# First norm on the tokens alone, clearing ahead of it, last norm by token tile, and twelve unused transposes on TensorE

### What is the reference?

```python
for i in range(DEPTH):                                  # DEPTH = 2
    h = rms_norm(x, attn_norm[i])
    x = x + mixing_layer(h, ...)                        # dilated + sparse attention
    h = rms_norm(x, ffn_norm[i])
    x = x + hierarchical_moe(h, ...)                    # 16 experts, 2 per token
    gate = sigmoid(rms_norm(x, ple_norm[i]) @ w_ple_gate[i])
    x = x + gate * (p[i] @ w_ple_proj[i])
return rms_norm(x, final_norm)                          # x * rsqrt(mean(x*x) + eps) * gain
```

### Which lines change?

In the first layer the norm waits for `x` only; the wait for `small` moves behind it. ACT does an early Square (it clears `kcbd`, formerly done by DVE) before anything lands, which brings its function table with it. POOL clears all attention tiles of the first layer ahead of its power; in the second layer it clears the keys only once DVE has scaled its tile. TensorE does twelve transposes of the identity into PSUM banks 4 to 7, which nothing reads, after the tables have landed and before the real ones. The last norm is taken apart: after each quarter DVE sums its squares and multiplies it by the gain; after a tile's second half POOL takes the power of that tile alone and DVE scales the tile, except the right half of tile 1, which ACT scales. The store is three transfers instead of two.

```diff
@@ pe_layer
+            if l == 0:
+                pe.wait_ge(s["padded"], 3)
+                for i in range(WARM):                     # WARM = 12
+                    nc.tensor.transpose(ps[:, 4 + i % 4, 0:P], ident, ident)
+            turn(0, xn)
             pe.wait_ge(small_sem, 16 * l + 16)
-            turn(0, xn)
             turned_in(0)
@@ act_layer
-            act.wait_ge(small_sem, 16 * l + 16)
...
             norm(0)
+            act.wait_ge(small_sem, 16 * l + 16)
             evac_turned(0, 0)
@@ pool_layer
             if l:
                 pool.wait_ge(s["ple_x"], cum(l - 1, "ple_x", 4))
-            nc.gpsimd.memset(blk[:], 0.0).then_inc(s["blk_zero"], 1)
-            pool.wait_ge(s["blk_zero"], cum(l, "blk_zero", 1))
-            inverse_rms(0)
-            pool.wait_ge(s["rstd_ready"], cum(l, "rstd_ready", 1))
-            for q in range(2):
...
+                clear_blocks()
+                inverse_rms(0)
+                pool.wait_ge(s["rstd_ready"], cum(l, "rstd_ready", 1))
+                pool.wait_ge(s["xn_dve"], cum(l, "xn_dve", 1))
+                clear_keys()
+            else:
+                clear_blocks()
+                clear_keys()
+                pool.wait_ge(s["zeroed"], cum(l, "zeroed", 4))
+                pool.wait_ge(table_sem, 16)
+                inverse_rms(0)
...
+        def last_norm(dve, t, half):
+
+            V = nc.vector
+            at = slice(half * 512, (half + 1) * 512)
+            V.tensor_tensor_reduce(y[:, at], x[:, t, at], x[:, t, at], 1.0 / D, 0.0, ALU.mult, ALU.add,
+                                   fsq[:, half, t:t + 1]).then_inc(s["fin_half"], 1)
+            if half:
+                dve.wait_ge(s["fin_half"], 2 * half + t + 1)
+                V.tensor_scalar(fms[:, t:t + 1], fsq[:, 1, t:t + 1], fsq[:, 0, t:t + 1], EPS, ALU.add, ALU.add
+                                ).then_inc(s["fin_sum"], 1)
+            if t == 0 and half == 0:
+                dve.wait_ge(fgain_sem, 16)
+            V.tensor_tensor(xn[:, t, at], x[:, t, at], fgain[:, at], ALU.mult).then_inc(s["fin_x"], 1)
+            if half:
+                dve.wait_ge(s["fin_x"], 2 * half + t + 1)
+                dve.wait_ge(s["fin_rstd"], t + 1)
+                n = 512 if t == TT - 1 else D
+                V.tensor_scalar(xn[:, t, 0:n], xn[:, t, 0:n], frstd[:, t:t + 1], None, ALU.mult
+                                ).then_inc(s["fin_dve"], 1)
@@ dve_layer
+            norm(0)
             dve.wait_ge(small_sem, 16 * l + 16)
-            norm(0)
             evac_turned(0, 0)
...
+                if l == DEPTH - 1:
+                    dve.wait_ge(s["ple_x"], cum(l, "ple_x", n + 1))
+                    last_norm(dve, t, half)
@@ sync
-                for t in range(TT):
-                    sp.wait_ge(s["xn_dve"], cum(DEPTH, "xn_dve", t + 1))
-                    sp.dma_start(o[:, t, :], xn[:, t, :]).then_inc(out_sem, 16)
+                sp.wait_ge(s["fin_dve"], 1)
+                sp.dma_start(o[:, 0, :], xn[:, 0, :]).then_inc(out_sem, 16)
+                sp.wait_ge(s["fin_dve"], 2)
+                sp.dma_start(o[:, 1, 0:512], xn[:, 1, 0:512]).then_inc(out_sem, 16)
+                sp.wait_ge(s["fin_act"], 1)
+                sp.dma_start(o[:, 1, 512:D], xn[:, 1, 512:D]).then_inc(out_sem, 16)
@@ scalar
+                act.wait_ge(s["padded"], 2)
+                nc.scalar.activation(kcbd[:].rearrange("p g n -> p (g n)"), vbd[:, 0, 0:P], ACT.Square
+                                     ).then_inc(s["padded"], 1)
...
+                nc.scalar.activation(xn[:, 1, 512:D], xn[:, 1, 512:D], ACT.Copy, scale=frstd[:, 1:2]
+                                     ).then_inc(s["fin_act"], 1)
```

More of the change, by code:

```diff
@@ L32 @@
 PAIRS = NE // 2
+WARM = 12
 EPS = 1e-6
@@ L300, in build_trunk @@
             scattered added
-            ple_q ple_z ple_th ple_x padded""".split()
+            ple_q ple_z ple_th ple_x padded fin_half fin_sum fin_rstd fin_x fin_dve fin_act""".split()
         s = {n: sem("l_" + n) for n in names}
@@ L950, in inverse_rms, with clear_blocks, clear_keys @@
                                         ).then_inc(s["rstd_ready"], 1)
+            def clear_blocks():
+                nc.gpsimd.memset(blk[:], 0.0).then_inc(s["blk_zero"], 1)
+                pool.wait_ge(s["blk_zero"], cum(l, "blk_zero", 1))
+            def clear_keys():
+                for q in range(2):
+                    lo = HD - q * HD
+                    if q:
+                        pool.wait_ge(s["zeroed"], cum(l, "zeroed", 2))
+                    nc.gpsimd.memset(kbz[lo:lo + HD, :, :, q, :], 0.0).then_inc(s["zeroed"], 1)
+                    pool.wait_ge(s["zeroed"], cum(l, "zeroed", 2 * q + 1))
+                    nc.gpsimd.memset(kaz[lo:lo + HD, :, q, :], 0.0).then_inc(s["zeroed"], 1)
             if l:
                 pool.wait_ge(s["ple_x"], cum(l - 1, "ple_x", 4))
-            nc.gpsimd.memset(blk[:], 0.0).then_inc(s["blk_zero"], 1)
-            pool.wait_ge(s["blk_zero"], cum(l, "blk_zero", 1))
-            inverse_rms(0)
-            pool.wait_ge(s["rstd_ready"], cum(l, "rstd_ready", 1))
-            for q in range(2):
[L959 to L964, removed]
+                clear_blocks()
[9 more added lines that the diff above has]
+                inverse_rms(0)
             pool.wait_ge(s["wo_out"], cum(l, "wo_out", 1))
@@ L971, in pool_layer @@
             inverse_rms(2)
+        fsq = work[:, pr_at:pr_at + 2 * TT].rearrange("p (h t) -> p h t", h=2)
+        fms = work[:, pr_at + 2 * TT:pr_at + 3 * TT]
+        frstd = work[:, pr_at + 3 * TT:pr_at + 4 * TT]
+        def last_norm(dve, t, half):
[16 more added lines that the diff above has]
+                                ).then_inc(s["fin_dve"], 1)
         def dve_layer(dve, l, c):
@@ L1097, in evac_out @@
                               ).then_inc(s["oT_dve"], 1)
+            dve.wait_ge(table_sem, 16)
             cost_c = tab[:, C_CC:C_CC + TT * HB * NC].rearrange("p (n c) -> p n c", c=NC)
@@ L1350, in _ @@
                 o = out.rearrange("(t p) d -> p t d", p=P)
-                for t in range(TT):
-                    sp.wait_ge(s["xn_dve"], cum(DEPTH, "xn_dve", t + 1))
-                    sp.dma_start(o[:, t, :], xn[:, t, :]).then_inc(out_sem, 16)
-                sp.wait_ge(out_sem, 16 * TT)
+                sp.wait_ge(s["fin_dve"], 1)
[4 more added lines that the diff above has]
+                sp.dma_start(o[:, 1, 512:D], xn[:, 1, 512:D]).then_inc(out_sem, 16)
+                sp.wait_ge(out_sem, 16 * 3)
             @block.tensor
@@ L1363, in _ @@
             def _(act):
+                act.wait_ge(s["padded"], 2)
+                nc.scalar.activation(kcbd[:].rearrange("p g n -> p (g n)"), vbd[:, 0, 0:P], ACT.Square
+                                     ).then_inc(s["padded"], 1)
                 for l in range(DEPTH):
                     act_layer(act, l)
-                act.wait_ge(s["ple_x"], cum(DEPTH, "ple_x", 0))
-                nc.scalar.activation(xn[:, 1, :], x[:, 1, :], ACT.Square, accum_out=sq[:, 1:2]
-                                     ).then_inc(s["sq_act"], 1)
+                act.wait_ge(s["fin_x"], 4)
+                act.wait_ge(s["fin_rstd"], TT)
+                nc.scalar.activation(xn[:, 1, 512:D], xn[:, 1, 512:D], ACT.Copy, scale=frstd[:, 1:2]
+                                     ).then_inc(s["fin_act"], 1)
             @block.gpsimd
             def _(pool):
-                pool.wait_ge(table_sem, 16)
                 for l in range(DEPTH):
                     pool_layer(pool, l)
-                pool.wait_ge(s["ms_ready"], cum(DEPTH, "ms_ready", 1))
-                nc.gpsimd.tensor_tensor(rstd[:], sq[:], tab[:, C_POW:C_POW + TT], ALU.pow
-                                        ).then_inc(s["rstd_ready"], 1)
+                for t in range(TT):
+                    pool.wait_ge(s["fin_sum"], t + 1)
+                    nc.gpsimd.tensor_tensor(frstd[:, t:t + 1], fms[:, t:t + 1], tab[:, C_POW:C_POW + 1], ALU.pow
+                                            ).then_inc(s["fin_rstd"], 1)
             @block.vector
@@ L1383, in _ @@
                 V.memset(vbd[:], 0.0).then_inc(s["padded"], 1)
-                V.memset(kcbd[:], 0.0).then_inc(s["padded"], 1)
-                dve.wait_ge(s["padded"], 3)
-                dve.wait_ge(table_sem, 16)
+                dve.wait_ge(s["padded"], 2)
                 c = Chain(dve, s["chain_dve"])
@@ L1389, in _ @@
                     dve_layer(dve, l, c)
[L1390 to L1400, removed]
 def kernel(x, p, attn_norm, w_in, w_out, w_cmp_k1, w_cmp_k2, w_cmp_v1, w_cmp_v2, cmp_pos,
```

### What did one profiled run look like?

How to read it: one execution, slowest core, us unless ns; L and a number is a source line. 1 busy time by engine, 2 the same in 40 slices (tenths; PEclk the granted TensorE clock), 3 DMA queues, 4 the chain that set the end, 5 groups by cost and what they waited for, 6 DMA issues and landing times.

```text
span 931.8 us, 10893 instructions
## 1 busy us (share of the span) xinstructions
PE 868.2 (93%) x4192; PEld 479.4 (51%) x4192; DVE 282.5 (30%) x860; ACT 145.1 (16%) x395; POOL 17.9 (2%) x27
## 2 busy tenths in 40 slices
PE   3999999789999999999979999996999999999895
PEld 3887574354444344434468856644443444434342
DVE  2311482233222233222130118605212332222322
ACT  2020381100000000001111007601000000000011
POOL 2000000000000000000020000000000000000000
PEclk9999999979999999999989999997999999999998
DMA  9785206419999999996124922172699999999301
GB/s 379 314 318 219 95 1 239 168 58 392 430 428 429 428 429 428 429 426 267 74 91 181 358 94 91 30 287 90 263 392 423 434 428 428 429 428 428 155 1 45
DMA packets 18882, 256.87 MB, mean 276 GB/s; under 512 B 2080, under 2 KB 2080, under 8 KB 3232
## 3 DMA queue, kind: packets, MB, share of 16 engines
q1 hardware_dynamic: 17984, 245.93, 63.8%
q10 hardware_dynamic: 864, 10.49, 2.8%
HBM read 255.36 MB, written 1.05 MB: 275 GB/s over the span
## 4 chain that ended last, share of the span: by engine, by line
PE 85%; DVE 5%; issue 5%; DMA 3%; ACT 2%; POOL 0%; SPq 0%; DVEq 0%; POOLq 0%; ACTq 0%
PE ps L690 23%; PE ps L452 14%; PE ps L445 12%; PE ps L723 11%; PE ps L653 7%; PE ps L663 6%; DMA ring<-w_expert_up_dram 2%; PE ps L554 2%; PE ps L563 1%; PE ps L553 1%; PE ps L761 1%; PE ps L588 1%; PE ps L429 1%; PE ps L486 1%; ACT hT L814 1%
## 5 line engine op out<-in xcount | busy, mean ns | idle before, releaser
L690 PE MATMUL ps<-ring,work 128*64 128x512 f32 x960 | 209.3, 592 | 2.8 <-DVE work L1237 2.1
L452 PE MATMUL ps<-ring,hT 128*128 128x512 f32 (+2 forms) x448 | 155.1, 505 | 1.4 <-ACT hT L875 1.4
L690 PEld LDWEIGHTS ps<-ring,work 128*64 128x64 f32 x960 | 71.6, 137 | 136.8 <-issue 136.8
L452 PEld LDWEIGHTS ps<-ring,hT 128*128 128x128 f32 x448 | 76.4, 190 | 76.9 <-issue 74.6
L445 PE MATMUL ps<-hT,ring 128*128 128x256 f32 x512 | 113.7, 384 | 2.0 <-ACT hT L814 2.0
L723 PE MATMUL ps<-ring,work 128*64 128x512 f32 x512 | 113.4, 595 | 0.0
L445 PEld LDWEIGHTS ps<-hT,ring 128*128 128x128 f32 x512 | 98.1, 193 | 17.0 <-ACT hT L814 2.8
L723 PEld LDWEIGHTS ps<-ring,work 128*64 128x64 f32 x512 | 35.4, 137 | 66.7 <-issue 66.7
L653 PEld LDWEIGHTS ps<-work,xn 128*128 128x128 f32 x512 | 63.3, 205 | 12.1 <-issue 11.4
L663 PE MATMUL ps<-work 128*128 128x512 f32 x144 | 65.7, 596 | 3.4 <-DVE work L1284 2.0
L653 PE MATMUL ps<-work,xn 128*128 128x128 f32 x512 | 66.3, 291 | 0.6 <-DVE work L1221 0.6
(11 more groups left out here) (166 smaller groups left out, 564.2 us busy)
## 6 DMA issues: line engine op xcount, KB each, us to landing
ring<-w_expert_up_dram SPq DMA_DIRECT2D x32, 2048.0 KB, 16.1
ring<-w_expert_down_dram SPq DMA_DIRECT2D x32, 2048.0 KB, 12.0
ring<-w_expert_gate_dram SPq DMA_DIRECT2D x28, 2048.0 KB, 13.6
ring<-w_in_dram SPq DMA_DIRECT2D x10, 2048.0 KB, 9.7
ring<-w_out_dram SPq DMA_DIRECT2D x4, 2048.0 KB, 8.8
work<-w_expert_gate_dram ACTq DMA_DIRECT2D x4, 2048.0 KB, 9.7
ring<-w_ple_gate_dram SPq DMA_DIRECT2D x4, 2048.0 KB, 15.3
ring<-w_cmp_k_dram SPq DMA_DIRECT2D x2, 2048.0 KB, 14.8
```

The source lines that it names most:

```text
L452: m = mm(ps[:, bank, c:c + n], hT[:, k, t * P:(t + 1) * P], w[:, k, col:col + n], start=(k == 0), stop=(k == KT - 1))
L690: m = mm(ps[a * CAP:(a + 1) * CAP, b, :], xg[:, k, a * CAP:(a + 1) * CAP], w2[a][:, k, :], start=(k == 0), stop=(k == KT - 1))
```

### What were the times without the change?

| what | us |
|---|---|
| time, median of 3 (931.52 to 932.62) | 931.54 |
| the profiled execution's own time | 933.56 |
| its span in the trace | 931.8 |
| TensorE busy in it | 868.2 (93%) |
| VectorE busy | 282.5 (30%) |
| ScalarE busy | 145.1 (16%) |
| GpSimd busy | 17.9 (2%) |
| share of TensorE in the chain that ended last | 85% |

### What did the forecast say?

The prediction took TensorE to set the pace almost everywhere. Gains of 5.6 us (head, with rate), 0.5 (second layer) and 2.1 (tail) summed to 8.2, giving 923.3 us, between 921.2 and 925.8.

### Faster or slower?

New time over old: 0.9919, so faster.

The change made the kernel faster: 926.11 us (median of 6 runs, 923.58 to 928.59) against 933.95 us (6 runs, 931.52 to 936.52). The ratio is 0.9919, with a 95% interval of 0.989 to 0.9948, which is a gain of 7.6 us, between 4.9 and 10.3. The profiled execution took 923.58 us, its span is 921.8 us; that of before had 931.8.

A forecast was written before the change was run, and what follows sets the result against it.

The forecast's parts named there:

- The base, 931.54 us: Whole kernel: the time before the change, from which the forecast gain of 8.2 us was taken to give 923.3 us.
- the range of 921.2 to 925.8: Whole kernel: the bounds in us set around the forecast time of 923.3 us.
- The sum of 8.2 us: Whole kernel: total forecast gain, 5.6 us from the head with the rate, 0.5 from the second layer, 2.1 from the tail.
- The unused transposes win back 1.5 us of the 1.8: First layer's first 48 matmuls: twelve unused transposes beforehand recover 1.5 us of their slowness against the second layer's same 48.
- The head, 3.9 us from the start of the norm: Kernel start: with the norm no longer waiting for the small table, real transposes start near 9.5, about 3.9 us earlier.
- the 1 us estimated: First norm: VectorE's scaling takes 1 us without GpSimd's clearing beside it, instead of 1.52.
- Second layer, 0.5 us: Second layer's start: clearing moved behind the scaling saves about 0.5 us of the scaling's 1.52.
- Tail, 2.1 us: Kernel end: the last norm taken apart into pieces shortens what follows the last matmul by a net 2.1 us.
- its three parts: Tail: gain passes of 2.48 us become about 0.6; last square sum 0.6 less; two issues give back 0.3.

### Why the prediction missed, and what made the kernel faster

The main cause of the gain is the earlier first norm. With either rate of TensorE, it brings the work behind the first 48 projection matmuls forward by 4.2 us (28.41 to 24.22 us with 48 matmuls in 10.60 us, 30.32 to 26.12 with over 12). 2.3 us of it come from summing squares as soon as the tokens land, about 1.1 from the function table that ScalarE loads at 0.75 instead of in the norm, 0.8 from a scaling of 0.75 us instead of 1.52 without GpSimd's clearing beside it. The next largest part is the shorter last norm, 2.3 us, and 0.7 us come from the clearing moved in the second layer. That is 7.2 us from stages read in traces. The timed gain was 7.6 us here and 9.3 and 6.5 in two further sets.

Two steps of the prediction failed, both by reading one sample as fixed: the base from which the gain was taken, which put the time outside the range, and the worth of the unused transposes.

- *The base, 931.54 us, and the range of 921.2 to 925.8:* failed. The sum of 8.2 us was taken from 931.54, and gave 923.3. The kernel before measured 933.95 us beside the changed one's 926.11, so 2.4 us of the miss of 2.8 are the base and only 0.6 the gain (7.6, between 4.9 and 10.3). 931.54 was the median of three runs that lay low. In the order in which they are listed, the other three runs of the kernel before took 935.28 to 936.52 us, and the changed kernel has the same step: 923.58 to 925.31, then 926.91 to 928.59. The median gain is 6.8 us among the first three of each and 7.0 among the last three. A further 17 runs on one chip spread from 931.68 to 937.36 us. The range stood for doubts on the terms and put this spread at nothing, though the profiled execution, at 933.56 us, already lay 0.9 us above the slowest of the three runs.
- *The unused transposes win back 1.5 us of the 1.8 by which the first projection was slow:* failed too. The two durations, 12.43 us in the first layer and 10.60 in the second, were read as a cost of each execution, from a single trace. Neither is fixed. Without the unused transposes the same 48 matmuls took 10.60 us in one execution and 12.24 in another; in the second layer they took 10.60 in five traces and 12.2 to 12.4 in four. With the unused transposes the first 48 took 10.60 in all six traces, but the real transposes ahead of them anything from 1.97 to 3.62. Leaving them out cost 3.0 us in one set of timed runs and 0.25 in another; alone in the kernel before they gained 0.5 us, with an interval that holds nothing as well as 2 us. Their worth is somewhere from nothing to 3 us, and the runs here do not settle it more closely.
- *The head, 3.9 us from the start of the norm:* 3.9 us in the start of the real transposes (13.39 to 9.45). The waits were read correctly: both halves waited for the small table, and one then for a function table. That the number fits to a tenth is luck: the norm's tile was ready 4.2 us earlier, as the scaling took 0.75 us and not the 1 us estimated, and the unused transposes, which were to fit before that, took 0.2 to 0.3 us back. Without them the real ones started 4.2 to 4.5 us earlier. The shift reached the end of the first layer (6.3 us there, after 6.4 behind the first projection, the rate included). Putting back the first wait alone made the kernel 4.7 us slower in the timed runs; its trace bears out 0.8 to 1.7 us of that in the head, where the later transposes ran at the full rate.
- *Second layer, 0.5 us:* 0.7 us. The scaling fell to 0.75 us here too.
- *Tail, 2.1 us* (its three parts add to 2.2): 2.3 us. With the old last norm put back the stretch from the last addition to the end was 8.7 us again instead of 6.4. The added VectorE work fits into the waits of the gate at the layer's end, as was said: the four additions lie 22.25 us apart with either norm.

Part of the spread between executions has a source that the traces show. Around the norms and the routing TensorE waits and its granted clock falls from 2.4 to 1.2 GHz; how long it stays there differs between executions. Two traces of the changed kernel, with spans of 920.3 and 927.0 us, have mean granted clocks of 0.83, 0.89 and 0.83 against 0.66, 0.83 and 0.77 in the same three stretches of 30 us, 8.7 us of full-rate time less beside 6.7 us more of span. What moved whole groups of runs by 3 to 4 us is not shown, nor whether the shorter waits cost some of the clock: the changed kernel's median granted clock was 0.98 against 0.977 in one set of runs and 0.975 against 0.977 in another. The Trainium skill says in "TensorE: Matmul & The Clock Gate", section "Part 1: The HAM clock gate (the "warmup" mystery)", that the array runs at half its clock by default, that activity releases it, and that what watches the activity does not start anew with a kernel, so that the moment shifts from run to run. The traces agree that it shifts: 10.60 and 12.24 us for the same 48 matmuls of one program.

### What carries over to other kernels?

A norm should wait for its own data and nothing else: take gains, function tables and the clearing of other tiles out from between the data's landing and the first matmul, and read from the timeline which wait ends last. At the end of a kernel, do per piece what can be done per piece, so that only the last piece's share follows the last matmul. Do not size a term by the clock from one trace; take several traces of the same program, and treat what differs among them as chance. Put the spread of the base into the range of a forecast, and measure the base beside the change.

### What did the runs show of the hardware that was not expected?

- When TensorE's full rate comes after an idle start differs between executions of one program (10.60 and 12.24 us for its first 48 projection matmuls). Windows of 4 us in the changed kernel and in a trace of the same kernel without the unused transposes, in this order (the first pair is matmuls on PE, the third number from the end the granted clock):

```profile
14.00:18.00 4.00, 4.00 (x20) 3.54 (x19) 0.00 (x0) 0.00 (x0) 0.00 (x0) 1.00 0.97 412
```

```profile
14.00:18.00 4.00, 3.96 (x11) 3.29 (x12) 0.00 (x0) 0.00 (x0) 0.00 (x0) 1.00 0.94 401
```

  Twenty matmuls against eleven in the same 4 us: the second stretch runs at about half the rate, though the granted clock is listed as 1.00 in both. That column did not show the slow start of an execution; the count and the duration of the matmuls did. A later fall it did show: with the unused transposes alone added to the kernel before, it lists 0.66 for the same 4 us, in which the sixteen real transposes took 3.57 us.
- VectorE's scaling of 128 x 1024 float32 took 1.52 us beside GpSimd's memset and 0.75 us without it. The Trainium skill, "SBUF — State Buffer", section "Who interferes with whom", says that VectorE in a two-port mode and GpSimd hold a shared pair of ports in turn, the later one blocked for the whole instruction; the 0.77 us between the two durations agree in direction. Which one gave way is another matter: by the listed starts VectorE was first (11.72 against 11.75 us), and the memset beside it took 0.95 us, as it does alone; the one behind it took 1.38 instead of 0.95.
- The power of one column took GpSimd 0.93 us in the new last norm, beside VectorE's product with the gain, where that of two columns took 0.69 in the old one with VectorE idle. It is on the path to the end and takes 0.2 us of the tail's gain; its cause was not tried.
